# A two-layer decoder trunk on one core: merged parameter transfers, a moved tile of projections, and score levels placed one by one

## The chip, the core and the metric

The kernel runs on one core of a Trainium2 chip. Its time is the device time of one execution in microseconds (us). The core has TensorE (PE in the profile, its weight loads PEld), VectorE (DVE), ScalarE (ACT), GpSimd (POOL) and the SyncE queue (SP, or SPq where it issues transfers). They run side by side and wait for one another on semaphores.

## What is computed

The input is 256 tokens of width 1024, in float32. Two layers each do two things. First a token mixer: one input projection gives q, k, v, gates and a convolution input; gated linear attention in 4 heads (key width 64, value width 128) and a causal depthwise convolution of 31 taps over 512 channels run on these, and one output projection brings both back. Then a channel mixer: dense SwiGLU (inner width 2816) in layer 0, top-2-of-8 experts of the same size in layer 1. The reference, cut down:

```python
for l in range(2):
    h = rmsnorm(x, ln1_w[l])
    z = h @ w_in[l]                                   # q k v g gr ca cb
    log_a = log_sigmoid(gr @ w_gate_up[l] + b_gate[l]) / 16
    o = gla(q / 8, k, v, log_a)                       # decayed causal attention
    o = rmsnorm(o, gla_norm_w[l]) * silu(g)
    u = causal_dwconv(ca * sigmoid(cb), conv_w[l], conv_b[l])
    u = silu(layernorm(u, cn_w[l], cn_b[l]))
    x = x + concat(o, u) @ w_out[l]
    h = rmsnorm(x, ln2_w[l])
    x = x + (swiglu(h) if l == 0 else moe_top2_of_8(h))
return rmsnorm(x, final_norm_w)
```

## The kernel before

All weights come in units of 128x2048 float32 (1 MB), through eleven raw buffers. For each unit ScalarE makes the high part of every number (`hi`, line 611), VectorE the remainder (`lo`, line 1006), and TensorE multiplies three times (high by high, high by low, low by high). A unit of the input projection is 48 matmuls with 256 columns, in two halves of 24: halves by output channels (`channels`, lines 1731 to 1733) or by token tiles (`tokens_tile`, lines 1765 to 1767). In layer 0 the units come in the order V0, CA0, CB0, Q, K, V1, CA1, CB1, G0, G1; then come the four units of the output projection.

The order on each engine is written out by hand in one function `mixer(l)` for each engine; nothing reorders it.

At the start of layer 0 SP issues, one after the other, the tokens, the first unit, the narrow gate weights, the second unit, and then the small parameters: for each layer the taps (`tap_rows`) and five rows of vectors (`pv_rows`), one more row, then `wgu` and `rt_raw`, and behind these the unit of CB0 and all that follow. TensorE does tile 0 of V0, the narrow gate product (`narrow`), then turns the parameter rows into columns (`turn_params`, line 2080), which waits for all thirteen of these transfers, then tile 1 of V0 and CA0, with the gate logits (line 1888) between its halves. VectorE copies the turned parameters out (`taps`, `rt`, `pv`) and `gr_t`, which the gate logits wait for.

The attention scores are computed in nine levels, `level(0)` to `level(8)` (line 1985). Each level multiplies keys and queries that VectorE has scaled with decays (`decayed(n)`), in 8 to 16 small instructions with 64 rows of weights, into one of two pairs of PSUM banks; the levels 0 to 2 are read out by ScalarE (`coarse`), the others by VectorE (`level_read_out`), and level n+2 waits until level n is read. The levels stand between the projection units, mostly in pairs. Then follow the convolution on TensorE in 24 steps of two products (`conv`, line 1920), with `heads()` (scores by values), `turn_heads()` (line 1958) and the output projection (line 1804) with the layer norm's sums (lines 2061 and 2069) between its parts.

ScalarE places the convolution's result (`place`, line 729), VectorE adds the shifted half (`add_ahead`, line 1099), ScalarE squares the heads' output (`head_squares`, line 708), VectorE sums and gates it (`head_sums`, `head_gates`, lines 1173 and 1186); `turn_heads()` waits for that. One quarter of the channels is convolved by VectorE, tap by tap (31 taps, line 1131); `sum_groups(0)` (line 1114) waits for them, and TensorE's channel sums (line 2061) wait for it. A function of ScalarE that needs another table loads it; `preload` calls the function once on one number, so that the load comes early.

Of the kernel before, what the change touches and what calls it, by code (L numbers as in the profile page):

```python
# [34 lines left out]
def trunk(nc, x, ln1_w, w_in, w_gate_up, b_gate, gla_norm_w, conv_w, conv_b, cn_w, cn_b, w_out,  # L35
# [76 lines left out]
    with ctx:  # L112
# [26 lines left out]
        pv = sb("pv", [P, L, NPV])  # L139
# [19 lines left out]
        idle = sb("idle", [P, 48])  # L159
# [165 lines left out]


# [271 lines left out]
        def _(act):  # L598
# [46 lines left out]
            def mixer(l):  # L645
# [69 lines left out]
                def head_hi():  # L715

                    act.wait_ge(o_turned, l + 1)
                    for g in range(2):
                        act.activation(t_hi[:, 2 * g:2 * g + 2, :].rearrange("p h t -> p (h t)"), WB[g], ACT.Copy,
                                       scale=pv[:, l, PV_GN:PV_GN + 1]).then_inc(mix_hi, 1)  # L720

                def place(i):

                    act.wait_ge(conv_grouped, GROUPS_BEFORE[l] + i + 1)
                    c = ON_PE[l][i]
                    for h_ in range(2):
                        for j in range(2):
                            rows = slice(64 * h_ + 32 * j, 64 * h_ + 32 * (j + 1))
                            act.activation(acc[rows, c, :], conv_bank(l, i)[64 * j:64 * j + 32, T * h_:T * (h_ + 1)], ACT.Identity,
                                           bias=pv[rows, l, PV_CB + c:PV_CB + c + 1]).then_inc(conv_placed, 1)  # L730
# [8 lines left out]
                for k in range(KT):  # L739
                    act.activation(Difs[:, 0, k, :], YB[:, 1, T * k:T * (k + 1)], ACT.Abs,  # L740
                                   bias=pv[:, l, PV_BG + k:PV_BG + k + 1]).then_inc(gate_abs, 1)
# [10 lines left out]
                if l == 0:  # L752
# [29 lines left out]
                    gates()  # L782
                    place(0)
                    preload(ACT.Sqrt)
# [6 lines left out]
                else:  # L791
# [28 lines left out]
                    gates()  # L820
                    place(0)
                    preload(ACT.Sqrt)
# [16 lines left out]
                for t in range(TT):  # L839
                    act.wait_ge(c_scaled, TT * l + t + 1)  # L840
                    for c in range(CT):
                        act.activation(by_tile[t][:, c, :], acc[:, c, P * t:P * (t + 1)], ACT.Silu,
                                       scale=pv[:, l, PV_CW + c:PV_CW + c + 1], bias=pv[:, l, PV_CBB + c:PV_CBB + c + 1]).then_inc(c_silu, 1)
                    act.wait_ge(c_silu, CT * (TT * l + t + 1))
                    act.activation(t_hi[:, HEADS:HEADS + CT, P * t:P * (t + 1)], by_tile[t], ACT.Copy).then_inc(c_hi, 1)
# [152 lines left out]
        def _(dve):  # L998
# [83 lines left out]
            def mixer(l):  # L1082
# [35 lines left out]
                def conv(count):  # L1118

                    for chain, c, w in DVE_CONV[l][done[0]:done[0] + count]:  # L1120
                        dst = acc_odd[:] if chain != c else acc[:, c, :]
                        before_it = len([1 for a, _, k in DVE_CONV[l] if a == chain and k < w])
                        if w == 0:
                            dve.wait_ge(cu_ready, 2 * l + c // 2 + 1)
                            dve.tensor_scalar(dst, cu[:, c, 0:T], taps[:, l, 0, c:c + 1],
                                              pv[:, l, PV_CB + c:PV_CB + c + 1], ALU.mult, ALU.add).then_inc(conv_step[chain], 1)
# [63 lines left out]
                def head_lo(g):  # L1190

                    dve.wait_ge(mix_hi, 2 * l + g + 1)
                    dve.scalar_tensor_tensor(out=t_lo[:, 2 * g:2 * g + 2, :].rearrange("p h t -> p (h t)"),
                                             in0=WB[g], scalar=pv[:, l, PV_GN:PV_GN + 1],
                                             in1=t_hi[:, 2 * g:2 * g + 2, :].rearrange("p h t -> p (h t)").bitcast(F32),
                                             op0=ALU.mult, op1=ALU.subtract).then_inc(mix_lo, 1)
# [18 lines left out]
                if l == 0:  # L1215
# [3 lines left out]
                    dve.tensor_reduce(ident4[:], ident[:].rearrange("p (s j) -> p j s", s=4), AX, ALU.add).then_inc(ident4_ready, 1)  # L1219
# [4 lines left out]
                    dve.tensor_copy(pv[:].rearrange("p l c -> p (l c)"),  # L1224
                                    YB[:, 2, pv_at:pv_at + L * NPV]).then_inc(params_ready, 1)
# [3 lines left out]
                dve.tensor_copy(gr_t, YB[0:2 * RANK, 0, 0:T]).then_inc(gr_copied, 1)  # L1229
                lo(b + 5 if l else b + 2)  # L1230
                dve.wait_ge(logit_done, l + 1)
                dve.wait_ge(gate_abs, KT * (l + 1))
                for k in range(KT):
                    ins = dve.tensor_scalar(cum[:, k, :], YB[:, 1, T * k:T * (k + 1)], pv[:, l, PV_BG + k:PV_BG + k + 1], 0.0,
                                            ALU.add, ALU.min)
# [66 lines left out]
                else:  # L1302
# [33 lines left out]
                    add_ahead(0)  # L1336
                    head_sums(0)
# [5 lines left out]
                    conv(5)  # L1343
# [367 lines left out]
        def _(pe):  # L1711
# [169 lines left out]
            def mixer(l):  # L1881
# [132 lines left out]
                if l == 0:  # L2014
                    turn_params()
                    tokens_tile("V0", 1)
# [29 lines left out]
                conv(2)  # L2046
                level(8)
                conv(6)
# [26 lines left out]
            def turn_params():  # L2075

                pe.wait_ge(rows_ready, 16 * (6 * L + 1))
# [201 lines left out]
```

## Time and profile before

| | |
|---|---|
| median of 3 runs | 1210.83 us (1210.68 to 1210.93) |
| the profiled execution | 1211.27 us |
| its span, first to last instruction | 1209.4 us |
| mean granted clock of TensorE | 0.997 |
| TensorE busy | 1191.6 us (99% of the span) |
| VectorE, ScalarE, GpSimd busy | 966.9, 784.1, 93.9 us |

The span is shorter than the execution by 1.87 us, which lies around it. Busy time of TensorE is time in which a matmul was in the array; the starts of neighbouring matmuls tell more, since their ends overlap.

### The profile page before, as it was taken

How to read it: one execution, taken by the hardware profiler on the slowest of the kernel's cores; microseconds unless marked ns; L12 is line 12 of the kernel's file. 1: busy time of each engine (PE TensorE's matmuls, PEld its weight loads, DVE VectorE, ACT ScalarE, POOL GpSimd, SP SyncE). 2: the span in 40 equal slices, each digit the busy share in tenths (PEclk: the TensorE clock that was granted, in tenths of full speed). 3: DMA queues.
4: the chain of work that ended last, by engine and by line, in shares of the span. 5: the costliest groups of instructions: out<-in, count | busy, mean ns of one | idle time of the engine just before them, and what ended most of it. 6: DMA issues, size and time to landing. Idle time of an engine off the chain costs nothing.

```text
span 1209.4 us, 16633 instructions
## 1 busy us (share of the span) xinstructions
PE 1191.6 (99%) x6712; PEld 1020.5 (84%) x6712; DVE 966.9 (80%) x890; ACT 784.1 (65%) x693; POOL 93.9 (8%) x160
## 2 busy tenths in 40 slices
PE   8999999999999999999999999999999999999997
PEld 7997999999899788888888888888888888888885
DVE  4988664445667879899979879879889879979987
ACT  5857644334565757677677768668668668767764
POOL 8320000000122000000000000000000000000000
PEclk9999999999999999999999999999999999999999
DMA  8982555555557259999999999999999999999980
GB/s 246 354 247 73 192 174 180 197 181 179 204 176 242 67 190 360 387 369 390 378 368 392 374 377 385 375 377 386 377 387 374 383 383 372 379 386 374 395 331 37
DMA packets 185003, 362.78 MB, mean 300 GB/s; under 512 B 10568, under 2 KB 70746, under 8 KB 184922
## 3 DMA queue, kind: packets, MB, share of 16 engines
q1 hardware_dynamic: 178170, 343.22, 79.4%
q0 software_dynamic: 6736, 18.43, 4.3%
q8 instruction: 56, 0.92, 0.3%
q14 instruction: 25, 0.20, 0.1%
q10 hardware_dynamic: 16, 0.00, 0.0%
HBM read 350.64 MB, written 7.86 MB: 296 GB/s over the span
## 4 chain that ended last, share of the span: by engine, by line
PE 93%; DVE 3%; ACT 1%; SPq 1%; issue 1%; DMA 0%; ACTq 0%; DVEq 0%
PE YB L2215 18%; PE WBS L2194 13%; PE WBS L2196 13%; PE WBS L2195 13%; PE YB L1804 5%; PE WBS L1731 5%; PE WBS L1733 4%; PE WBS L1732 4%; PE YB L2206 2%; PE WBS L1765 2%; PE YB L2230 2%; PE WBS L1767 2%; PE WBS L1766 2%; PE YB L1985 1%; PE YB L1785 1%; PE YB L1731 1%
## 5 line engine op out<-in xcount | busy, mean ns | idle before, releaser
L1006 DVE TENSOR_TENSOR w_lo<-raw,w_hi 128x2048 fp32r<-128x2048 f32 x319 | 716.1, 2285 | 85.8 <-ACT w_hi L611 85.6
L611 ACT ACTIVATE w_hi<-raw 128x2048 fp32r<-128x2048 f32 x324 | 598.3, 1914 | 12.8 <-DMA raw<-in_w_in 8.4
L2194 PE MATMUL WBS<-w_hi,t_hi 128*128 128x512 f32 x704 | 279.0, 396 | 0.5 <-DVE w_lo L1006 0.5
L2196 PE MATMUL WBS<-w_hi,t_lo 128*128 128x512 f32 x704 | 275.1, 391 | 0.0
L2195 PE MATMUL WBS<-w_lo,t_hi 128*128 128x512 f32 x704 | 274.2, 389 | 0.0
L2194 PEld LDWEIGHTS WBS<-w_hi,t_hi 128*128 128x128 f32 x704 | 132.2, 188 | 29.5 <-issue 2.5
L2196 PEld LDWEIGHTS WBS<-w_hi,t_lo 128*128 128x128 f32 x704 | 132.1, 188 | 28.5
L2195 PEld LDWEIGHTS WBS<-w_lo,t_hi 128*128 128x128 f32 x704 | 132.4, 188 | 26.3
L1731 PE MATMUL WBS<-t_hi,w_lo 128*128 128x256 f32 x448 | 127.5, 285 | 0.0
L1732 PE MATMUL WBS<-t_hi,w_hi 128*128 128x256 f32 x448 | 126.8, 283 | 0.0
L1733 PE MATMUL WBS<-t_lo,w_hi 128*128 128x256 f32 x448 | 126.7, 283 | 0.0
L957 ACT ACTIVATE eT_hi<-YB 128x512 fp32r<-128x512 f32 (+1 forms) x48 | 27.1, 564 | 145.4 <-PE YB L2230 145.4
L2215 PE MATMUL YB<-w_hi,eT_hi 128*128 128x512 f32 x320 | 100.4, 395 | 0.3 <-DVE eT_lo L1655 0.3
L2215 PE MATMUL YB<-w_hi,eT_lo 128*128 128x512 f32 x320 | 99.2, 391 | 0.0
L2215 PE MATMUL YB<-w_lo,eT_hi 128*128 128x512 f32 x320 | 99.0, 390 | 0.0
L1731 PEld LDWEIGHTS WBS<-t_hi,w_lo 128*128 128x128 f32 x448 | 85.3, 191 | 1.3 <-issue 0.7
L1732 PEld LDWEIGHTS WBS<-t_hi,w_hi 128*128 128x128 f32 x448 | 85.4, 191 | 0.4
L1733 PEld LDWEIGHTS WBS<-t_lo,w_hi 128*128 128x128 f32 x448 | 85.4, 191 | 0.0
L2215 PEld LDWEIGHTS YB<-w_lo,eT_hi 128*128 128x128 f32 x320 | 60.1, 188 | 13.6
L2215 PEld LDWEIGHTS YB<-w_hi,eT_lo 128*128 128x128 f32 x320 | 60.1, 188 | 12.8
L2215 PEld LDWEIGHTS YB<-w_hi,eT_hi 128*128 128x128 f32 x320 | 59.4, 188 | 12.8 <-issue 0.7
L963 ACT ACTIVATE eg<-WBS 128x512 f32<-128x512 f32 (+1 forms) x48 | 26.9, 560 | 64.9 <-PE WBS L2196 64.9
(320 smaller groups left out, 1390.9 us busy)
## 6 DMA issues: line engine op xcount, KB each, us to landing
raw<-in_we_down SPq DMA_DIRECT2D x88, 1024.0 KB, 7.1
raw<-in_we_gate SPq DMA_DIRECT2D x80, 1024.0 KB, 6.8
raw<-in_we_up SPq DMA_DIRECT2D x80, 1024.0 KB, 6.8
raw<-in_w_in SPq DMA_DIRECT2D x19, 1024.0 KB, 5.8
raw<-in_wd_gate SPq DMA_DIRECT2D x11, 1024.0 KB, 5.3
raw<-in_wd_up SPq DMA_DIRECT2D x11, 1024.0 KB, 5.3
raw<-in_wd_down SPq DMA_DIRECT2D x11, 1024.0 KB, 4.9
raw<-in_w_out SPq DMA_DIRECT2D x8, 1024.0 KB, 9.3
```

The costliest lines, as they stand in the source:

```text
L611: act.activation(w_hi[:, hi_slot(n, item), :], raw[slot][:], ACT.Copy).then_inc(hi_ready, 1)
L957: act.activation(eT_hi[:, 0:w, :], YB[:, 3, 0:P * w].rearrange("p (f t) -> p f t", f=w), ACT.Copy).then_inc(eT_hi_ready, 1)
L963: act.activation(eg[:, 0:w], WB[c % 2][:, 0:w], ACT.Silu).then_inc(egate_ready, 1)
L1006: dve.tensor_tensor(w_lo[slot][:], raw[slot][:], w_hi[:, hi_slot(n, item), :].bitcast(F32), ALU.subtract).then_inc(lo_ready, 1)
L1731: pe.matmul(dst, lo[:, k, cols], t_hi[:, k, :], start=(k == 0), stop=False)
L1732: pe.matmul(dst, hi[:, k, cols], t_hi[:, k, :], start=False, stop=False)
L1733: ins = pe.matmul(dst, hi[:, k, cols], t_lo[:, k, :], start=False, stop=(k == KD - 1))
L1804: ins = pe.matmul(YB[:, 2 * t + half, :], a[:, k0 + k, tok], w[:, k, HALF * half:HALF * (half + 1)], start=(first and k == 0 and s), stop= ...
L2194: pe.matmul(bank, xs_hi[:, k0 + k, :], hi[:, k, :], start=start, stop=False)
L2195: pe.matmul(bank, xs_hi[:, k0 + k, :], lo[:, k, :], start=False, stop=False)
L2196: ins = pe.matmul(bank, xs_lo[:, k0 + k, :], hi[:, k, :], start=False, stop=stop)
L2215: ins = pe.matmul(YB[:, half, :], a[:, f, :], w[:, k, HALF * half:HALF * (half + 1)], start=(first and s), stop=(last and e))
```

## The change

Seven edits, all in the two mixers:

1. The parameters of both layers come in one transfer each: six transfers in place of twelve. `pv` has its columns in another order, and `param(...)` finds them.
2. In layer 0 TensorE does tile 1 of V0 before `turn_params()`, not after it.
3. VectorE makes `ident4` after `gr_t`, not before the other copies.
4. The levels 2 and 3 stand between the halves of CA1 and of CB1, and the levels 4 to 7 behind one half each of G0 and G1; level 8 follows level 7 directly.
5. The first eight convolution steps on TensorE stand together behind level 8, where two stood ahead of it.
6. The preload for `Sqrt` on ScalarE stands ahead of `place(0)`.
7. In layer 1, three of VectorE's last five taps stand behind `add_ahead(0)`, and two remain where five were.

`idle` grows from 48 to 64 columns. The core of the diff:

```diff
-            def small(l):
-                sp.dma_start(tap_rows[2 * TAPS * l:2 * TAPS * (l + 1), :], conv_w[l, :, 0:2 * P].rearrange("w (c p) -> w c p", p=P)).then_inc(rows_ready, 16)
+            def small():
+                sp.dma_start(tap_rows[0:2 * TAPS * L, :], conv_w[:, :, 0:2 * P].rearrange("l w (c p) -> (l w) c p", p=P)).then_inc(rows_ready, 16)
                 for src, at0, k in ((b_gate, PV_BG, KT), (conv_b, PV_CB, CT), (cn_w, PV_CW, CT), (cn_b, PV_CBB, CT), (gla_norm_w, PV_GN, 1)):
-                    r = l * NPV + at0
-                    sp.dma_start(pv_rows[r:r + k, :], src[l].rearrange("(c p) -> c p", p=P)).then_inc(rows_ready, 16)
+                    sp.dma_start(pv_rows[L * at0:L * (at0 + k), :], src.rearrange("l (c p) -> (l c) p", p=P)).then_inc(rows_ready, 16)
...
-                        for layer in range(L):
-                            small(layer)
+                        small()
...
                     gates()
+                    preload(ACT.Sqrt)
                     place(0)
-                    preload(ACT.Sqrt)
                     head_squares()
...
-                    dve.tensor_reduce(ident4[:], ident[:].rearrange("p (s j) -> p j s", s=4), AX, ALU.add).then_inc(ident4_ready, 1)
...
                 dve.tensor_copy(gr_t, YB[0:2 * RANK, 0, 0:T]).then_inc(gr_copied, 1)
+                if l == 0:
+                    dve.tensor_reduce(ident4[:], ident[:].rearrange("p (s j) -> p j s", s=4), AX, ALU.add).then_inc(ident4_ready, 1)
...
                     add_ahead(0)
+                    conv(3)
                     head_sums(0)
...
-                    conv(5)
+                    conv(2)
                     sum_groups(0)
...
                 if l == 0:
+                    tokens_tile("V0", 1)
                     turn_params()
-                    tokens_tile("V0", 1)
...
-                channels("CA1")
-                level(2)
-                level(3)
-                channels("CB1")
+                channels("CA1", between=lambda: level(2))
+                channels("CB1", between=lambda: level(3))
                 gates_tile(0, 0)
+                level(4)
                 gates_tile(0, 1)
-                level(4)
                 level(5)
                 gates_tile(1, 0)
+                level(6)
                 gates_tile(1, 1)
-                level(6)
                 level(7)
-                conv(2)
                 level(8)
-                conv(6)
+                conv(8)
                 heads()
...
-                pe.wait_ge(rows_ready, 16 * (6 * L + 1))
+                pe.wait_ge(rows_ready, 16 * 7)
```

## Rows read from the trace of the kernel before

**Rows 1.** The page, busy time of TensorE (us, share of span, instructions).

```profile
PE 1191.6 (99%) x6712; PEld 1020.5 (84%) x6712; DVE 966.9 (80%) x890; ACT 784.1 (65%) x693; POOL 93.9 (8%) x160
```

**Rows 2.** Waits of TensorE: us in total, times, longest.

```profile
PE YB L2080 <- DMA pv_rows<-in_ln_w: 2.8, 1, 2.8
```

**Rows 3.** Timeline of TensorE, layer 0, narrow product to CA0's first half (start, us).

```profile
16.16 0.28 PE L1743 MATMUL YB<-t_lo,gr_both 128*32 128x256 f32 x1
19.28 0.33 PE L2080 MATMUL YB<-ident,tap_rows 124*128 124x124 f32 x1 [2.83 <-DMA pv_rows<-in_ln_w]
19.71 0.39 PE L1765 MATMUL WBS<-w_hi,t_hi 128*128 128x256 f32 x1
24.18 0.28 PE L1731 MATMUL WBS<-t_hi,w_lo 128*128 128x256 f32 x1
...
26.94 0.28 PE L1733 MATMUL WBS<-t_lo,w_hi 128*128 128x256 f32 x1
```

**Rows 4.** Two stretches by windows: length, busy by engine, granted clock, DMA share, GB/s.

```profile
10.00:16.40 6.40, 6.19 (x49) 5.39 (x47) 4.35 (x8) 4.44 (x7) 5.48 (x18) 1.00 0.61 179
...
20.20:23.80 3.60, 3.60 (x20) 3.60 (x19) 0.78 (x4) 0.66 (x1) 1.75 (x4) 0.53 1.08 370
```

**Rows 5.** Timeline of the SP queue, the small transfers (start, us).

```profile
9.52 0.82 SPq L382 DMA_DIRECT2D tap_rows<-in_conv_w  x1
...
12.65 0.67 SPq L382 DMA_DIRECT2D tap_rows<-in_conv_w  x1
...
15.69 0.27 SPq L411 DMA_DIRECT2D pv_rows<-in_ln_w  x1
...
17.31 18.96 SPq L399 DMA_DIRECT2D raw<-in_w_in  x8
```

**Rows 6.** Timelines of ScalarE and VectorE, layer 0: CB0's unit and the gate chain.

```profile
23.14 1.92 ACT L611 ACTIVATE w_hi<-raw 128x2048 fp32r<-128x2048 f32 x1 [6.77 <-DMA raw<-in_w_in]
...
28.38 0.84 ACT L740 ACTIVATE Difs<-YB,pv 128x256 f32<-128x256 f32 x2 [1.81 <-PE YB L1888]
...
33.88 2.27 DVE L1006 TENSOR_TENSOR w_lo<-raw,w_hi 128x2048 fp32r<-128x2048 f32 x1
```

**Rows 7.** Timeline of TensorE, layer 0, the levels 4 and 5.

```profile
75.37 0.28 PE L1767 MATMUL WBS<-w_hi,t_lo 128*128 128x256 f32 x1
75.58 1.11 PE L1985 MATMUL YB<-qkE 64*128 64x64 f32 x16
76.52 1.06 PE L1985 MATMUL YB<-lnw 64*128 64x64 f32 x16
77.51 0.39 PE L1765 MATMUL WBS<-w_hi,t_hi 128*128 128x256 f32 x1
```

**Rows 8.** Timeline of VectorE, layer 0: the operand of level 5.

```profile
74.64 0.69 DVE L1167 TENSOR_TENSOR lnw<-qk,Difs 128x512 f32<-128x512 f32 x1
```

**Rows 9.** Timelines of ScalarE and VectorE, the ends of both mixers.

```profile
92.31 1.28 ACT L617 ACT_TABLE_LOAD   x1
...
396.75 1.28 DVE L1173 TENSOR_REDUCE o_ss<-qk 128x4 f32<-128x512 f32 x2 [1.55 <-ACT qk L708]
...
406.64 0.43 DVE L1114 TENSOR_TENSOR shifted<-acc 128x256 f32<-128x256 f32 x1
```

**Rows 10.** Timeline of TensorE, the ends of both mixers.

```profile
98.62 1.09 PE L1958 MATMUL WBS<-ident,qk 128*128 128x128 f32 x8 [0.54 <-DVE qk L1186]
...
101.98 0.70 PE L1804 MATMUL YB<-w_hi,t_hi 128*128 128x512 f32 x2
...
108.44 0.60 PE L2069 MATMUL WBS<-shifted,ones 128*128 128x128 f32 x3
...
400.85 1.09 PE L1958 MATMUL WBS<-ident,qk 128*128 128x128 f32 x8 [0.47 <-DVE qk L1186]
...
404.21 0.70 PE L1804 MATMUL YB<-w_hi,t_hi 128*128 128x512 f32 x2
...
411.82 2.05 PE L2069 MATMUL WBS<-shifted,ones 128*128 128x128 f32 x16 [0.39 <-ACT shifted L833]
```

More of the change, by code:

```diff
@@ L138, in trunk @@
         NPV = KT + 3 * CT + 1
-        pv = sb("pv", [P, L, NPV])
+        pv = sb("pv", [P, L * NPV])
         s_gr = ExitStack()
@@ L158, in trunk @@
         number = sb("number", [P, EXTRA, NE])
-        idle = sb("idle", [P, 48])
+        idle = sb("idle", [P, 64])
         s0 = ExitStack()
@@ L324, in trunk, with param @@
         PV_BG, PV_CB, PV_CW, PV_CBB, PV_GN = 0, KT, KT + CT, KT + 2 * CT, KT + 3 * CT
+        def param(l, at0, count, k=0):
+            return slice(L * at0 + count * l + k, L * at0 + count * l + k + 1)
         DVE_CONV = [[(w % 2 if ON_PE[l][0] == 1 else c, c, w) for w in range(TAPS) for c in range(ON_PE[l][0])] for l in range(L)]
@@ L719, in head_hi @@
                         act.activation(t_hi[:, 2 * g:2 * g + 2, :].rearrange("p h t -> p (h t)"), WB[g], ACT.Copy,
-                                       scale=pv[:, l, PV_GN:PV_GN + 1]).then_inc(mix_hi, 1)
+                                       scale=pv[:, param(l, PV_GN, 1)]).then_inc(mix_hi, 1)
                 def place(i):
@@ L729, in place @@
                             act.activation(acc[rows, c, :], conv_bank(l, i)[64 * j:64 * j + 32, T * h_:T * (h_ + 1)], ACT.Identity,
-                                           bias=pv[rows, l, PV_CB + c:PV_CB + c + 1]).then_inc(conv_placed, 1)
+                                           bias=pv[rows, param(l, PV_CB, CT, c)]).then_inc(conv_placed, 1)
                 if l:
@@ L740, in mixer @@
                     act.activation(Difs[:, 0, k, :], YB[:, 1, T * k:T * (k + 1)], ACT.Abs,
-                                   bias=pv[:, l, PV_BG + k:PV_BG + k + 1]).then_inc(gate_abs, 1)
+                                   bias=pv[:, param(l, PV_BG, KT, k)]).then_inc(gate_abs, 1)
                 act.wait_ge(gate_abs, KT * (l + 1))
@@ L820, in mixer @@
                     gates()
+                    preload(ACT.Sqrt)
                     place(0)
-                    preload(ACT.Sqrt)
                     head_squares()
@@ L842, in mixer @@
                         act.activation(by_tile[t][:, c, :], acc[:, c, P * t:P * (t + 1)], ACT.Silu,
-                                       scale=pv[:, l, PV_CW + c:PV_CW + c + 1], bias=pv[:, l, PV_CBB + c:PV_CBB + c + 1]).then_inc(c_silu, 1)
+                                       scale=pv[:, param(l, PV_CW, CT, c)], bias=pv[:, param(l, PV_CBB, CT, c)]).then_inc(c_silu, 1)
                     act.wait_ge(c_silu, CT * (TT * l + t + 1))
@@ L1125, in conv @@
                             dve.tensor_scalar(dst, cu[:, c, 0:T], taps[:, l, 0, c:c + 1],
-                                              pv[:, l, PV_CB + c:PV_CB + c + 1], ALU.mult, ALU.add).then_inc(conv_step[chain], 1)
+                                              pv[:, param(l, PV_CB, CT, c)], ALU.mult, ALU.add).then_inc(conv_step[chain], 1)
                         elif before_it == 0:
@@ L1193, in head_lo @@
                     dve.scalar_tensor_tensor(out=t_lo[:, 2 * g:2 * g + 2, :].rearrange("p h t -> p (h t)"),
-                                             in0=WB[g], scalar=pv[:, l, PV_GN:PV_GN + 1],
+                                             in0=WB[g], scalar=pv[:, param(l, PV_GN, 1)],
                                              in1=t_hi[:, 2 * g:2 * g + 2, :].rearrange("p h t -> p (h t)").bitcast(F32),
@@ L1223, in mixer @@
                                       ALU.mult).then_inc(router_ready, 1)
-                    dve.tensor_copy(pv[:].rearrange("p l c -> p (l c)"),
-                                    YB[:, 2, pv_at:pv_at + L * NPV]).then_inc(params_ready, 1)
+                    dve.tensor_copy(pv[:], YB[:, 2, pv_at:pv_at + L * NPV]).then_inc(params_ready, 1)
                 if l == 0:
@@ L1233, in mixer @@
                 for k in range(KT):
-                    ins = dve.tensor_scalar(cum[:, k, :], YB[:, 1, T * k:T * (k + 1)], pv[:, l, PV_BG + k:PV_BG + k + 1], 0.0,
+                    ins = dve.tensor_scalar(cum[:, k, :], YB[:, 1, T * k:T * (k + 1)], pv[:, param(l, PV_BG, KT, k)], 0.0,
                                             ALU.add, ALU.min)
```

## The prediction

> **What bounds the kernel.** I read the page first: TensorE is busy for 1191.6 of 1209.4 us [rows 1], so only its idle time, its clock and its instruction stream count. The list of its waits is led by one of 2.8 us before the parameter rows are turned [rows 2]; of the others that this change touches, the two before the heads are turned, 0.54 and 0.47 [rows 10], are the largest. The timeline around the first shows a second loss, which no list of waits has: after the gap the matmuls of V0's second tile start slowly. I then followed the queues that feed this place (SP, ScalarE, VectorE), and last the ends of both mixers, line by line. TensorE has no wait of note in the dense layer or the experts, and transfers there are issued when TensorE frees a buffer, so what is saved in the mixers should arrive at the end whole.
>
> **The start of layer 0 (edits 1 to 3).** Before: the last narrow matmul starts at 16.16, the turning at 19.28 after an idle 2.83, V0's tile 1 at 19.71, CA0 at 24.18 [rows 3]. That is 8.02 us from the narrow product to CA0. CA0's first 24 matmuls start from 24.18 to 26.94, 23 steps, 0.12 each [rows 3]. So a tile of 24 should take 2.88, and about 0.10 for the change of operand, 2.98; V0's tile 1 took 4.47. [...]
>
> After: tile 1 of V0 needs nothing that is not there (its unit and both token tiles are split before the narrow product runs), so it follows at 16.41 and ends at about 19.39. Then come the two transposes, 0.43 as before (19.28 to 19.71), and CA0 at 19.83, with 0.10 more behind its first matmul, which tile 1 bore before. So CA0 is 24.18 - 19.83 - 0.10 = 4.25 us earlier, if the rows are in by 19.39. They were in by 19.28 with thirteen transfers, so the move alone fills the wait. Bounds: 2.8 if the slow clock comes all the same, 4.4 if no operand change costs anything.
>
> What has to follow by 4.25 us? First the parameter copies: the turned rows reach VectorE at 19.8, the three copies and `gr_t` take about 1.0 us together with `ident4` now behind them (0.38, moved out of this chain), and the logits want `gr_t` at 22.8. Covered by 1.9 us; `ident4` itself is wanted only some 30 us later. Second the unit of CB0. Its split on ScalarE starts at 23.14 after a wait of 6.77 for the transfer [rows 6], which SP issued at 17.31 [rows 5], 5.8 us earlier. With CB0 due on TensorE at 26.9 instead of 31.2, and the gate chain's ScalarE work (first `Abs`, 28.38 [rows 6]) due at 28.38 - 4.25 = 24.1, the unit must be split (1.92) and the `Exp` table be loaded (1.28 and 0.2) by 24.1: it must land by about 20.7. Here the merged transfers matter. SP is held by the first layer's six from 9.52 to 12.65 and by the second's from 12.65 to 15.69 [rows 5]. Each merged transfer carries twice the rows, yet the issue time goes hardly by size: 0.82 and 0.67 for 62 rows of taps, 0.25 to 1.01 for one to four rows. I take 3.1 us saved for the second six less 0.2 for the longer ones: 2.9, so CB0's unit is issued at 14.4 and lands at 20.2. It is in time with 0.5 us to spare, and the later units, 2.9 us earlier too, stay ahead of their use (a unit is used in 5.9 us and lands about every 3). Bounds for the saving: 3.1 (size is free) and 0 (an issue takes twice as long for twice the rows).
>
> [...]
>
> If the unit lands late, what comes next is the gate chain: from `Abs` at 28.38 to the end of Q's `lo` (33.88 + 2.27 = 36.15 [rows 6]) is 7.77 us, and Q's first matmul was at 37.06, so TensorE has 0.91 us of slack at Q, and beyond it pays one for one. The rest of the layer hangs on work that moves with this chain; the VectorE queue from 31.9 to 68.9 is full without a gap but starts earlier too, and the first level had 3.7 us of slack to its operand.
>
> **The levels one by one (edit 4).** Price of one more change of operand: the last token matmul starts at 75.37 and level 4 at 75.58, 0.21 where a step is 0.12: 0.09 more. Level 5 starts 0.94 later, the next projection 1.93 after level 4, and its second matmul another 0.22 on, 0.10 more than a step [rows 7]. Level 5 itself took 0.99 against 0.94. So each island more costs 0.19 to 0.24. The pairs 2 and 3, 4 and 5, 6 and 7 are split: three islands more, 0.6 to 0.7 a layer. Level 8 joins level 7, and the first convolution steps are not split (edit 5): eight instructions took 1.02 there against 0.91 at the pace of the others, and level 8 1.09 against 0.94 to 0.99, so 0.1 to 0.2 back. Net 0.45 a layer, 0.9 in both; bounds 0.3 (nearly all hidden) and 1.5 (each island twice as dear, the nearest other row being the transposes' 0.43).
>
> Do the levels now wait for their operands? Level 5 is the tightest: in the old times it now starts at about 76.5, and its operand is made from 74.64 to 75.33 [rows 8], 1.2 us before. Level 3 moves later, level 2 finds its operand 2.8 us ahead (0.94 of idle VectorE in layer 1 goes). Level 6 gets three microseconds more. The read-outs are behind their levels, so each is due earlier and none is in the way. What does this edit buy? The last read-out (line 1211) comes about 1 us earlier against TensorE, since level 8 stands ahead of all the convolution.
>
> **The end of layer 0 (edit 6).** The table load of 1.28 at 92.31 [rows 9], with its one-element call 1.5, sat between placing and squaring; it goes into 4.66 us in which ScalarE was idle ahead of `place(0)`. Squares could start at 93.2 (placing ends 92.25, the heads' product at 93.1) instead of 93.82. VectorE, a microsecond earlier from the read-out on, ends its taps at 91.7 and `add_ahead(0)` at 92.8 instead of 94.5, so the sums start at 93.7, not 94.5. The gating ends about 97.8, and TensorE wants it at 98.08: the 0.54 of [rows 10] go. Value 0.54, bounds 0.2 and 0.54. Behind it nothing else in layer 0 waits.
>
> **The end of layer 1 (edits 6 and 7).** Here `add_ahead(0)` is bound by placing (done at 394.6), so it ends 0.15 earlier, at 395.05; three taps of 0.4 fill 395.1 to 396.3, where VectorE was idle for 1.55 [rows 9]; the sums start at 396.36, not 396.75. So 0.39 of the 0.47 wait [rows 10] goes. Then VectorE has two taps and not five before `sum_groups(0)`: its first sum, at 406.64 [rows 9], comes at about 405.1. What that was worth shows against layer 0, whose VectorE had no taps there: from the first output matmul to the squares' sums took 108.44 - 101.98 = 6.46 in layer 0 and 411.82 - 404.21 = 7.61 in layer 1 [rows 10]. The 1.15 are three short waits for VectorE and ScalarE, and I take 1.06 of them as gone, since a half `lo` still ends just when the first sum is ready. Sum 1.45, bounds 0.8 and 1.6.
>
> **The sum.** 4.25 + 0.54 + 1.45 - 0.9 = 5.3 us. The profiled execution, span 1209.4 and 1.87 around it, becomes 1204.1 and 1205.9. The median of the runs lies 0.44 below the profiled execution, so 1210.83 - 5.3 = 1205.5.
>
> **The rivals.** (a) The merged issues save next to nothing on SP: CB0's unit starts its split at 23.14 as before. `Abs` then starts at 26.6, not 24.1, 2.5 late; Q's slack of 0.91 takes its part, and 1.6 is lost: 1207.1. [...] For it speaks that taps are many short rows; against it, that one row was issued in 0.25 as four were. 8 in 100. (b) The slow clock comes all the same, because the first 16 us with their many small transposes are thin and not only the gap is: 1.49 back, 1207.0. Against it: the clock was 1.00 from 10 to 16.4 us, behind those transposes [rows 4]. 7 in 100. (c) Slower than before: the merged rows land late, as fewer and longer transfers with the next unit issued close behind them. TensorE waits at the turning, one for one, and at 2.8 of wait the slow clock of 1.5 comes too; it decides from a wait of 3.8 us, that is rows in at 23.2, almost 4 us later than now. At 5 us of wait it is 1205.5 + 5 + 1.5 = 1212.0. Against it: the last row landed within 3.6 us of its issue with thirteen in the queue. 3 in 100. (d) The gain is lost further on, say since a unit or a level is late where I see slack: about 1210. 4 in 100.
>
> **The numbers.** The main case has 78 in 100, its own range 1204.3 to 1206.9. (a) and (b) lie at up to 1207.1. The range of 8 in 10 is 1204.2 to 1207.6. About 0.2% (2.4 us) is what a measurement of this kernel can tell from no change. Faster by over that is below 1208.4: the main case, (a), (b), 0.92 with a little off for surprises; the same 0.05, mostly (d); slower 0.03.
>
> **What would show it.** Right: no wait before line 2080, a granted clock of 1.00 all through 20 to 24 us, CA0 at 19.8; CB0's unit split from 20 and its issue at 14.4; no wait before line 1958 in layer 0 and under 0.15 in layer 1; 6.5 us from the first output matmul to line 2069 in layer 1; each lone level between two projection halves 1.13 from last to first start. Wrong: an idle TensorE at CB0 or Q (then edit 1 gave less), at a level (then VectorE is late), or a slow clock elsewhere.

## The result, and the profile after

The changed kernel takes 1203.28 us (median, 1203.12 to 1203.36, 4 runs), the kernel before 1210.76 beside it: a ratio of 0.9941, 95% interval 0.9924 to 0.9958. It is faster, as forecast, but by 7.5 us where 5.3 were forecast, and it lies below the range (1204.2 to 1207.6).

The page of the changed kernel (busy time by engine) answers to [rows 1], and its list of TensorE's waits to [rows 2]:

```profile
PE 1187.9 (99%) x6712; PEld 1019.9 (85%) x6712; DVE 966.3 (80%) x890; ACT 784.2 (65%) x693; POOL 94.2 (8%) x160
```

```profile
PE YB L1995 <- POOL ones L482: 2.0, 1, 2.0
PE WBS L1876 <- DVE h L1030: 0.9, 3, 0.4
PE WBS L2194 <- DVE w_lo L1008: 0.5, 1, 0.5
```

The wait of 2.8 for the rows is gone, and the two before the heads are turned [rows 10] are not listed any more. The instructions are the same 6712, yet busy time fell by 3.7.

TensorE's timeline of the start, the end of the narrow product to CA0 (answers to [rows 3]):

```profile
15.78 0.28 PE L1746 MATMUL YB<-t_lo,gr_both 128*32 128x256 f32 x1
15.90 0.27 PE L1768 MATMUL WBS<-w_hi,t_hi 128*128 128x256 f32 x1
...
18.77 0.27 PE L2080 MATMUL YB<-ident,tap_rows 124*128 124x124 f32 x1
18.97 0.25 PE L2080 MATMUL YB<-ident,pv_rows 38*128 38x38 f32 x1
19.15 0.39 PE L1734 MATMUL WBS<-t_hi,w_lo 128*128 128x256 f32 x1
```

CA0 starts at 19.15 where it was 24.18: 5.03 earlier. Its windows, in the columns of [rows 4], show no slow stretch:

```profile
10.00:16.00 6.00, 6.00 (x51) 5.65 (x50) 3.93 (x8) 4.03 (x6) 5.21 (x16) 1.00 0.94 236
16.00:20.00 4.00, 4.00 (x34) 3.79 (x33) 3.04 (x5) 0.11 (x1) 3.60 (x7) 1.00 1.04 345
20.00:24.00 4.00, 4.00 (x30) 3.47 (x29) 1.84 (x3) 3.34 (x4) 3.37 (x6) 1.00 1.10 353
```

The SP queue (answers to [rows 5]) and ScalarE at CB0's unit (to [rows 6]):

```profile
8.69 0.83 SPq L386 DMA_DIRECT2D tap_rows<-in_conv_w  x1
9.57 0.82 SPq L388 DMA_DIRECT2D pv_rows<-in_b_gate  x1
...
11.79 0.27 SPq L413 DMA_DIRECT2D pv_rows<-in_ln_w  x1
...
13.41 7.38 SPq L402 DMA_DIRECT2D raw<-in_w_in  x4
```

```profile
20.63 1.92 ACT L613 ACTIVATE w_hi<-raw 128x2048 fp32r<-128x2048 f32 x1 [4.52 <-DMA raw<-in_w_in]
...
23.97 0.82 ACT L742 ACTIVATE Difs<-YB,pv 128x256 f32<-128x256 f32 x2
```

The six merged transfers hold SP for 3.10 (8.69 to 11.79), as one layer's six did before (3.13), so the second six are saved whole. CB0's unit is issued 3.90 earlier, but its split starts only 2.51 earlier, 7.22 after the issue where it was 5.83 ([rows 5] and [rows 6]). `Abs` still has no wait.

A lone level on TensorE between two projection halves, with the matmul ahead of it and the one behind:

```profile
53.90 0.28 PE L1736 MATMUL WBS<-t_lo,w_hi 128*128 128x256 f32 x1
54.10 1.11 PE L1988 MATMUL YB<-qkE 64*128 64x64 f32 x16
55.14 0.39 PE L1734 MATMUL WBS<-t_hi,w_lo 128*128 128x256 f32 x1
```

1.24 pass from the last to the first projection start, where 1.13 were forecast. At the ends of the mixers (answers to [rows 10]) the turning and the squares' sums start without a wait:

```profile
93.97 0.55 PE L1961 MATMUL WBS<-ident,qk 128*128 128x128 f32 x3
...
103.83 0.82 PE L2069 MATMUL WBS<-shifted,ones 128*128 128x128 f32 x5
...
396.20 0.66 PE L1961 MATMUL WBS<-ident,qk 128*128 128x128 f32 x4
...
406.01 0.60 PE L2069 MATMUL WBS<-shifted,ones 128*128 128x128 f32 x3
```

Set beside the trace of before, such starts give a lead at each point, start before less start after. A lead compares two single executions, so it also holds what differs by chance between them: the last narrow matmul, ahead of all that the leads are meant to price, started at 15.78 where it was 16.16, which is 0.38 of each lead. This is the view that settles the case:

| point on TensorE | before | after | lead | step |
|---|---|---|---|---|
| level 0, layer 0 | 54.51 | 49.55 | 4.96 | +4.96 start |
| heads, layer 0 | 90.24 | 85.99 | 4.25 | -0.71 levels |
| heads turned, layer 0 | 98.62 | 93.97 | 4.65 | +0.40 |
| squares' sums, layer 0 | 108.44 | 103.83 | 4.61 | -0.04 |
| level 0, layer 1 | 356.81 | 351.94 | 4.87 | +0.26 dense layer |
| heads, layer 1 | 392.54 | 388.38 | 4.16 | -0.71 levels |
| heads turned, layer 1 | 400.85 | 396.20 | 4.65 | +0.49 |
| squares' sums, layer 1 | 411.82 | 406.01 | 5.81 | +1.16 |
| first turning of an expert | 461.00 | 455.21 | 5.79 | -0.02 |
| the same, last expert | 1119.81 | 1112.07 | 7.74 | +1.95 |
| late in the last expert | 1192.23 | 1184.16 | 8.07 | +0.33 |

But for the dense layer's 0.26, up to the experts these are the steps that were forecast, each some tenths off (the start by 0.7). In the dense layer and then evenly through eight experts, where no edited line is, another 2.5 come (0.26, 1.95 and 0.33). Grouped by line and shape from 430 us to the end, the second product of the experts shows where. Before:

```profile
L2215 PE MATMUL YB<-w_hi,eT_hi 128*128 128x512 f32 x320 | 100.4, 395 | 0.3 <-DVE eT_lo L1655 0.3
L2215 PE MATMUL YB<-w_hi,eT_lo 128*128 128x512 f32 x320 | 99.2, 391 | 0.0
L2215 PE MATMUL YB<-w_lo,eT_hi 128*128 128x512 f32 x320 | 99.0, 390 | 0.0
```

After:

```profile
L2215 PE MATMUL YB<-w_hi,eT_hi 128*128 128x512 f32 x320 | 99.4, 392 | 0.3 <-DVE eT_lo L1658 0.3
L2215 PE MATMUL YB<-w_lo,eT_hi 128*128 128x512 f32 x320 | 98.7, 390 | 0.0
L2215 PE MATMUL YB<-w_hi,eT_lo 128*128 128x512 f32 x320 | 98.5, 389 | 0.0
```

The same code and shapes, 1 to 3 ns less each: 298.6 - 296.6 = 2.0 us. What differs is an address. `idle` grew by 16 columns, 64 bytes in every partition, and all tensors allocated behind it (the experts' turned activations `eT_hi` and `eT_lo`, the dense layer's `dT_hi`, `h`, the scores and more) moved by 64 bytes; the weights `w_hi` and `w_lo` and the split tokens stand ahead of it and did not.

### The profile page after: what moved, and what is told of

Same layout as the page of the kernel before. It is cut to its first block, busy times and chain, and to the rows that moved or that the text cites. A ratio compares the mean times of both kernels' runs of the same rounds, so it can differ in the third digit from the quotient of the medians.

```text
span 1201.4 us, 16627 instructions
## 1 busy us (share of the span) xinstructions
PE 1187.9 (99%) x6712; PEld 1019.9 (85%) x6712; DVE 966.3 (80%) x890; ACT 784.2 (65%) x693; POOL 94.2 (8%) x160
## 3 DMA queue, kind: packets, MB, share of 16 engines
q0 software_dynamic: 6736, 18.43, 4.4%
## 4 chain that ended last, share of the span: by engine, by line
PE 95%; DVE 3%; ACT 1%; issue 1%; DMA 0%; ACTq 0%; DVEq 0%
PE YB L2215 18%; PE WBS L2194 13%; PE WBS L2196 13%; PE WBS L2195 13%; PE YB L1807 6%; PE WBS L1734 5%; PE WBS L1736 4%; PE WBS L1735 4%; PE YB L2206 2%; PE WBS L1768 2%; PE WBS L1769 2%; PE WBS L1770 2%; PE YB L2230 2%; PE YB L1788 1%; PE YB L1988 1%; PE WBS L1923 1%
```

## The experiments

Ratios are to the kernel before, with 95% intervals; leads are read as in the table above. Each run's time is the median.

**e1_whole.** The changed kernel once more, with no edit.

> The changed kernel again, unaltered, timed beside the kernel before on one chip. The two traces differ by 5.8 us at the experts' start (439.83 against 434.05) and by 8.0 at the end; the 2.2 us grow evenly over the eight experts, where no instruction was changed. Theory 'another chip': the two profiles are from different chips that differ by 0.3% in rate; on one chip the gain is what the mixers gave, 5.6 to 6.0 us. Rival 'the experts run faster': the gain is 7.5 us here too, and the experts of this run take 767.3 us or less from their start to the end of the span.

1203.56 (5 runs), 0.9939 [0.9925, 0.9952], 7.0 faster by medians; its leads are 4.91 at level 0, 5.79 at the first expert and 7.67 at the last. The surplus is the kernel's own.

**e2_idle64.** The kernel before with the buffer alone.

```diff
-        idle = sb("idle", [P, 48])
+        idle = sb("idle", [P, 64])
```

> The kernel before with idle at 64 columns and nothing else: every tensor allocated behind it lies 64 bytes per partition further on. Theory 'another chip': no change, within 0.3 us of before. Rival 'the experts run faster because their tensors moved': about 2.2 us faster, all of it in the experts.

1207.79 (10 runs), 0.9976 [0.9967, 0.9986], 2.8 faster by medians. In its trace the lead grows by 0.29 in the dense layer (-0.39 to -0.10) and by 1.93 from the first to the last expert (-0.07 to 1.86), the growth of the changed kernel. The buffer is the missing term.

**e12_whole48.** The converse: all seven edits, `idle` at 48.

```diff
-        idle = sb("idle", [P, 64])
+        idle = sb("idle", [P, 48])
```

> The changed kernel with idle left at 48 columns. Theory: 2.3 us slower than the changed kernel in the traces, 2.0 of it in the experts and 0.3 ahead of them; the time, 1205.6 to 1205.9, is what the seven edits alone give, against 1205.5 forecast. Rival 'chance of the run': as the changed kernel.

1205.91 (5 runs), 0.9962 [0.9948, 0.9976]. Its lead is 5.19 at the squares' sums of layer 1, 5.18 at the first expert and 5.16 at the last: no growth. The seven edits are worth 4.7 by medians (1210.65 beside it), near the 5.3 forecast and inside the range; 2.35 (against e1) to 2.6 (against the changed kernel's first runs) come with the buffer.

**e3_start_only.** Edits 1 to 3 of the change's diff as they stand there, `idle` at 48.

> Edits 1 to 3 alone (merged transfers, tile 1 of V0 ahead of the turning, ident4 later). The trace of the changed kernel has CA0 5.0 us earlier where 4.25 was forecast: 0.31 because V0 itself starts earlier. My forecast: 4.25 faster. By the trace of after: 4.9 to 5.0, if the earlier V0 comes from the change and not from the run; 4.4 to 4.7 if it is chance.

1206.47 (5 runs), 0.9965 [0.9952, 0.9979]. That is 4.1 by medians. In the trace the lead is 4.94 at the gate logits and 4.8 from there to the end; 0.38 of it stand already at the last narrow matmul (15.78). The start was sized at 4.25, between the two measures: the profiled execution of before lay 0.44 above its median.

**e5_move_only.** Edit 2 alone.

```diff
                 if l == 0:
+                    tokens_tile("V0", 1)
                     turn_params()
-                    tokens_tile("V0", 1)
```

> Edit 2 alone: tile 1 of V0 ahead of the turning, with twelve transfers as before. My working: the idle 2.8 and the slow clock of 1.5 go (4.25), but CB0's unit is still issued behind twelve small transfers, its split starts near 23 us while the gate chain wants ScalarE from 24.1, and TensorE loses 1.6 at Q: 2.7 faster. Rival 'merging brings nothing': 4.2 or more, as in the start alone (4.1 by the medians, 4.8 by the traces).

1208.93 (10 runs), 0.9983 [0.9973, 0.9992], 1.9 faster by medians where 2.7 was expected. The clock stays at 1.00 from 16 to 24 us and the lead is 3.89 at the gate logits, but only 1.65 behind Q. (In this execution the last narrow matmul started late, at 16.84; counted from there the two are 4.57 and 2.33.) Two of TensorE's waits say why, one at CB0 and one at Q:

```profile
PE WBS L1731 <- DVE w_lo L1006: 1.1, 1, 1.1
...
PE YB L1731 <- DVE w_lo L1006: 0.7, 1, 0.7
```

In this execution SP issued CB0's unit at 18.43 and ScalarE began to split it at 24.19. The move without the merge turns the wait for rows into one for a unit.

**e6_merge_only.** Edits 1 and 3, without the move.

```diff
-                        for layer in range(L):
-                            small(layer)
+                        small()
```

> Edits 1 and 3 alone: merged transfers, but the turning still ahead of tile 1 of V0. The rows land about 3 us earlier, near 16.2, just when the narrow product ends: TensorE waits 0 to 0.6 us and not 2.8, and the slow clock does not come. Then this alone is worth about as much as edits 1 to 3 together, 3.8 to 4.8 faster. Rival 'the fixed time of a transfer, not the issues, sets the landing': the wait shrinks by 0.3 only and the slow clock stays, under 0.6 faster.

1207.37 (8 runs), 0.9974 [0.9963, 0.9984], 3.5 faster by medians and a lead of 3.9, 3.6 when counted from the last narrow matmul (15.88). TensorE still waits for the rows, but 0.7 and not 2.8:

```profile
PE YB L2082 <- DMA pv_rows<-in_ln_w: 0.7, 1, 0.7
```

No slow stretch follows this short gap (one execution). Merging is the larger part. By medians it is worth 3.5 alone, moving 1.9 alone, both 4.1; by leads counted from the last narrow matmul 3.6, 2.3 and 4.4.

**e7_levels_only.** Edits 4 and 5 alone.

```diff
-                channels("CA1")
-                level(2)
-                level(3)
-                channels("CB1")
+                channels("CA1", between=lambda: level(2))
+                channels("CB1", between=lambda: level(3))
...
-                conv(2)
                 level(8)
-                conv(6)
+                conv(8)
```

> Edits 4 and 5 alone. In the trace of the changed kernel they cost 0.7 us a layer before the heads' product; they bring the last read-out some 0.4 earlier. Alone: 0.9 to 1.4 slower in the traces, with the waits before the heads' turning a little shorter. Forecast in the prediction: 0.9 slower, less what the waits give back.

1211.87 (10 runs), 1.0006 [0.9996, 1.0016]: the sign is not settled by its times. In its trace the lead is -0.68 at the heads of layer 0, and falls by 0.71 more to those of layer 1 (-0.60 to -1.31). Next to nothing comes back at the turnings, 0.06 and 0.00. The trace thus has the cost that the times leave open.

**e8_ends_only.** Edits 6 and 7 alone.

```diff
+                    preload(ACT.Sqrt)
                     place(0)
-                    preload(ACT.Sqrt)
...
                     add_ahead(0)
+                    conv(3)
...
-                    conv(5)
+                    conv(2)
```

> Edits 6 and 7 alone. The waits before the heads' turning (0.54 and 0.47) should all but go and the three short waits before the squares' sums in layer 1 (1.06): 1.5 to 2.0 faster in the traces, since without the levels alone the last read-out comes 0.4 later. If edit 4 is what makes room for them: under 1.0.

1209.89 (10 runs), 0.9992 [0.9982, 1.0001], 1.0 faster by medians, which its interval does not settle either. Its trace gains nothing at the turning of layer 0 (1.93 to 1.94), but 0.31 at that of layer 1 and 1.10 more by the squares' sums. The 1.93 that it has at the start are no effect of the edits: 0.32 stand at the last narrow matmul already, and this execution had the gap of 2.7 and yet no slow stretch behind it, in the windows' columns:

```profile
16.00:19.00 3.00, 0.28 (x3) 0.14 (x1) 2.35 (x1) 0.28 (x1) 2.75 (x4) 1.00 0.54 62
20.00:24.00 4.00, 4.00 (x36) 4.00 (x35) 0.55 (x3) 1.20 (x1) 1.86 (x5) 1.00 1.09 368
```

**e4_pairs_kept.** The changed kernel without edits 4 and 5, that is with the diff of e7_levels_only taken back.

> The changed kernel without edits 4 and 5: the levels stand in pairs and the first convolution steps are split as before. Theory 'islands cost and buy little': the levels cost 0.7 us a layer in the trace of after, and the waits at the ends of the mixers go without them too, thanks to the preload and the taps, save 0.1 to 0.3 a layer; so this is 0.8 to 1.3 us faster than the changed kernel. Rival 'they pay for themselves': the waits before the heads' turning come back in full (0.5 a layer) and it is within 0.4 us of the changed kernel.

1202.35 (5 runs), 0.9931 [0.9917, 0.9944]: 1.2 faster than the changed kernel beside it (e1_whole), and the lowest median of all. No lead is lost at the levels (5.03 at level 0 and at the heads of layer 0), nothing is won at the turning of layer 0 (5.04, where a wait of 0.5 is listed), 0.33 and 1.11 at the end of layer 1. So the single levels cost 0.71 in each layer, and what edits 4 and 5 give back is the room for edit 6 in layer 0 (0.40) and 0.16 to 0.2 in layer 1. The next run tells which of the two makes the room.

**e11_pairs_joined.** e4_pairs_kept with the levels 6, 7 and 8 together and the eight convolution steps behind them.

```diff
                 level(7)
-                conv(2)
                 level(8)
-                conv(6)
+                conv(8)
```

> The changed kernel with the levels in pairs as before, but level 8 directly behind level 7 and the first eight convolution steps unsplit (edit 5 without edit 4). Theory: one island less, 0.2 a layer, and the last read-out comes 1 us earlier, so some of the waits before the heads' turning (0.54 in layer 0 with the pairs kept) goes: 0.4 to 1.0 faster than the pairs kept. Rival: level 8 now waits for the read-out of level 6, which ends as level 7 does, 0.1 to 0.7 a layer, and the gain is nil.

1202.50 (4 runs), 0.9934 [0.9918, 0.9951], no gain. A level now waits for a bank to be read:

```profile
PE YB L1988 <- DVE att L1213: 1.0, 2, 0.5
```

So the two steps ahead of level 8 cover a read-out. The lead falls by 0.43 at the levels of each layer (4.77 to 4.34 in layer 0), and 0.60 comes back by the heads' turning of layer 0 (4.34 to 4.94), whose wait is gone from the list. So it is edit 5, level 8 ahead of all the convolution, that makes the room for edit 6; the single levels of edit 4 keep level 8 from waiting for its bank, at their own price.

**e9_idle80.** The kernel before, `idle` at 80: 64 bytes more than in e2_idle64.

```diff
-        idle = sb("idle", [P, 48])
+        idle = sb("idle", [P, 80])
```

> The kernel before with idle at 80 columns: the tensors behind it start 128 bytes further on than before, so again in the middle of a 128-byte line, where 64 columns put them at the start of one. Theory 'start of the 128-byte line': the experts take as long as in the kernel before (lead growing by less than 0.1 us from the first expert to the last), where 64 columns gained 2.0 there. Rival 'any move away from the old place' or 'the chip': 2 us gained again.

1214.70 (6 runs), 1.0034 [1.0021, 1.0046]: about 4 slower, which neither theory had. The lead falls by 0.89 in the dense layer (0.09 to -0.80) and by 2.69 from the first to the last expert. A start on a multiple of 128 bytes or off it is thus not the whole rule.

**e10_pad_et, e13_pad_et128, e14_pad_et192, e15_pad_et256.** In the kernel before, 64, 128, 192 and 256 bytes of padding ahead of `eT_hi`; of what the products read, only `eT_hi`, `eT_lo` and the selection matrices move.

```diff
+        se("beside_eT", [P, 16])
         eT_hi = se("eT_hi", [P, 4, P], F32R)
```

> The kernel before with 64 bytes laid ahead of eT_hi: in the experts, eT_hi, eT_lo, sel and selT start on a 128-byte line, everything of the mixers and of the dense layer and eg, eact and xg stay in its middle. Theory 'the stationary operand of the down projection': most of the 2.0 us, 1.6 to 2.0, is gained in the experts and nothing ahead of them. Rival 'the operands of VectorE and ScalarE or xg and eact': under 0.5.

> The kernel before with 128 bytes (32 columns) of padding ahead of the high part of the experts' turned activations, so that this tensor, its low part and the selection matrices behind it start at the same addresses as with `idle` at 80 columns (64 bytes past a multiple of 128), and all else stays. Theory A (only whether these operands start on a multiple of 128 bytes counts): as before, 1210.7 and 395, 391 and 390 ns in the experts' last product. Theory B (the exact address of these operands counts): as with `idle` at 80, 396 to 398 ns and about 2.6 slower, 1213.3. Theory C (with `idle` at 80 another tensor ahead of them made the loss): as before, 1210.7.

> The same with 192 bytes of padding; the operands start on the next multiple of 128 (of 512 too). Theory A: as with 64 bytes of padding, 1209.1, and 392, 390 and 389 ns. Theory B has no number: any step in the experts' last product away from 392, 390 and 389 ns speaks for it, a smaller one would show a still better address, a larger one that the cost rises with the address.

> The same with 256 bytes of padding, 64 bytes past a multiple of 128 again. Theory A: as before, 1210.7. Theory B: a third value for a start 64 bytes off, neither that of before (395, 391, 390 ns) nor that of 128 bytes of padding; if the cost rises with the address, slower than 1213.3.

They gave 1209.07 (10 runs), 0.9985 [0.9975, 0.9994]; 1214.78 (7 runs), 1.0034 [1.0022, 1.0046]; 1213.52 (9 runs), 1.0026 [1.0015, 1.0037]; and 1211.01 (10 runs), 1.0003 [0.9993, 1.0013]: by medians 1.6 faster, 3.9 slower, 2.6 slower and 0.1 slower. In none of them does the lead change in the dense layer by more than 0.03, where `idle` at 80 columns cost 0.89. The same group with 128 bytes of padding:

```profile
L2216 PE MATMUL YB<-w_hi,eT_hi 128*128 128x512 f32 x320 | 101.4, 398 | 0.3 <-DVE eT_lo L1656 0.3
L2216 PE MATMUL YB<-w_hi,eT_lo 128*128 128x512 f32 x320 | 100.7, 396 | 0.0
L2216 PE MATMUL YB<-w_lo,eT_hi 128*128 128x512 f32 x320 | 100.6, 395 | 0.0
```

With 256 bytes every mean of before is back, and the lead stays within 0.03 over the experts. The pattern so far repeats after 256 bytes, and "a multiple of 128" fails at 192.

**e16_shift128, e17_shift128_idle80.** Is it the place of the activations, or their place relative to the weights? In e16 a buffer of 128 bytes stands ahead of all tensors, so all move together; in e17 `idle` has 80 columns as well, so the weights move by 128 and the activations by 256.

```diff
+        sb("ahead", [P, 32])
         s_raw = ExitStack()
```

> The kernel before with a buffer of 128 bytes ahead of all others, so that every tensor, weights and turned activations alike, moves by 128 bytes and their places relative to one another stay. Theory A (the place of the experts' turned activations in a stretch of 256 bytes counts, by itself): 398, 396 and 395 ns in the experts' last product as with 128 bytes of padding, and all products of the dense layer and of the experts' first two weights, whose operands move too, change their duration; at least 2.6 slower, 1213.5 or more. Theory B (the place of the two operands of a product relative to each other counts): as before, 395, 391 and 390 ns, 1210.8.

> The kernel before with 128 bytes ahead of all tensors and `idle` at 80 columns: the weights and the split tokens move by 128 bytes, the experts' turned activations by 256, to a place that was worth the same as the old one. Theory A, if only the activations' place counts: the experts' last product as before, 395, 391 and 390 ns. Theory B: the activations stand 128 bytes further from the weights, as with 128 bytes of padding, 398, 396 and 395 ns, and 1213.5. A third, C (the place of the weights, as the operand that streams, counts too): another number again, and in both of these runs the products of the dense layer and of the experts' first weights leave their 396, 391 and 389 ns.

e16 gave 1209.97 (10 runs), 0.9994 [0.9984, 1.0004]:

```profile
L2216 PE MATMUL YB<-w_hi,eT_hi 128*128 128x512 f32 x320 | 100.4, 395 | 0.3 <-DVE eT_lo L1656 0.3
L2216 PE MATMUL YB<-w_hi,eT_lo 128*128 128x512 f32 x320 | 99.3, 391 | 0.0
L2216 PE MATMUL YB<-w_lo,eT_hi 128*128 128x512 f32 x320 | 98.9, 390 | 0.0
```

and e17 1214.60 (8 runs), 1.0030 [1.0019, 1.0040]:

```profile
L2216 PE MATMUL YB<-w_hi,eT_hi 128*128 128x512 f32 x320 | 101.4, 398 | 0.3 <-DVE eT_lo L1656 0.3
L2216 PE MATMUL YB<-w_lo,eT_hi 128*128 128x512 f32 x320 | 100.6, 395 | 0.0
L2216 PE MATMUL YB<-w_hi,eT_lo 128*128 128x512 f32 x320 | 100.6, 395 | 0.0
```

In e16 the activations stand at the place that was dear with 128 bytes of padding, and cost what they did before; in e17 they stand at a place that was worth the old one, and are dear. Both go with the distance between the two operands, as theory B had it, and theory A falls twice. The dense layer says the same: its lead falls by 0.93 in e17 (0.48 to -0.45), as in e9, and not at all in e16.

## Why the prediction was wrong in its size and right in its way

**The step that failed** is the sum: 4.25 + 0.54 + 1.45 - 0.9 has no term for "`idle` grows from 48 to 64 columns". I took the buffer as a place for the results of preloads, off every path, and did not ask what is allocated behind it. It measured 0.26 in the dense layer and 2.28 in the experts by the leads, 2.35 to 2.6 as the difference of medians between the whole kernel at 64 and at 48 columns. The bounds had no room for it. Nor could the rows I read have sized it: in the kernel before, one layout alone is seen.

**The start** was 4.96 by the lead, not 4.25, above the bound of 4.4, and 4.1 by the medians of e3. Tile 1 of V0 followed the narrow product within 0.12, at once, where I gave it 0.25; tile 1 and the two transposes took 0.11 and 0.05 less than I gave them; and in the traces shown the narrow product itself ended 0.38 earlier (15.78 against 16.16). That last part is not shown to come from the change: the last narrow matmul starts at 15.69 to 16.07 in the traces with merged transfers and at 15.84 to 17.53 in those without. The forecast for the slow clock held: V0's tile 1 took 4.47 before, 1.49 over 2.98, at a granted clock of 0.53 from 20.2 to 23.8 [rows 4], and after the change the clock is 1.00 all through 10 to 24 us. So did those for tile 1 (2.87 measured against 2.98) and for SP (CB0's unit issued at 13.41; 17.31 - 13.41 = 3.9, of which the queue itself saved 3.1 and an earlier beginning 0.8). What I had wrong here is the way from the issue to the split: I took 5.8 and it was 7.22. The issue came 1.0 ahead of my 14.4, so the two errors offset in part, by luck: the split started at 20.63 where I had 20.2, against a limit of 20.7. The gate chain is 4.4 earlier and not 4.9 as TensorE is, and 0.40 of Q's slack of 0.91 is left (its `lo` ends at 31.71, its first matmul starts at 32.11). Rival (a) is out: the six merged issues held SP for 3.10, 0.5 each, and CB0's split starts at 20.63, not at 23.14. Rival (b) is out by the windows, (c) by the turning without a wait, and (d) by the leads.

**The levels one by one** were sized at 0.45 a layer and cost 0.71 in each. The mechanism stands: three islands more. The price of an island was too low. It is read so: from the last projection start ahead to the second behind, a lone level takes 1.24 + 0.22 and a pair 2.14 + 0.22 (77.51 - 75.37 in [rows 7]), less two steps of 0.12 each 1.22 and 2.12. Two lone ones are 2.44, so 0.32 an island and not 0.19 to 0.24. Three of them are 0.96, less the 0.1 to 0.2 of the joined convolution 0.8.

**The end of layer 0** gave 0.40 of 0.54, and only together with edits 4 and 5: e8 and e4 have the preload moved and gain nothing there. I had named both conditions (the table load out of the way, and VectorE a microsecond earlier from the last read-out on) and put the value at the one; it belongs to the two together. By e11 the second comes from edit 5. Edits 4 and 5 net to a loss of 0.3 in this layer and 0.5 in the other.

**The end of layer 1** gave 0.49 + 1.16 = 1.65, of which 1.44 are there with the pairs kept: the 1.45 forecast, for the reason given. The rows of VectorE in the changed kernel show it, the three taps, the sums behind them without idle time, and the first group sum at 400.80, 5.84 earlier than in [rows 9]:

```profile
390.91 0.48 DVE L1133 SCALAR_TENSOR_TENSOR acc<-cu,taps,acc 128x256 f32<-128x256 f32 x1
...
392.10 1.27 DVE L1175 TENSOR_REDUCE o_ss<-qk 128x4 f32<-128x512 f32 x2
...
400.80 0.42 DVE L1116 TENSOR_TENSOR shifted<-acc 128x256 f32<-128x256 f32 x1
```

**The sum again**, by the leads: 4.96 - 0.71 + 0.40 - 0.04 + 0.26 - 0.71 + 0.49 + 1.16 - 0.02 + 1.95 + 0.33 = 8.07 of the profiled execution. Without the buffer's 0.26 and 2.28 (1.95 and 0.33) that is 5.53, against 5.3 forecast. That it comes so near is in part luck: the start gave 0.7 more than its term, the levels took 0.5 more than theirs, and the ends were 0.14 under and 0.20 over. By medians the whole is 7.5 and the seven edits alone 4.7 (e12), less than by leads, since the profiled execution of before lay above its median.

**What stays open.** The runs show that the activations' place counts relative to what is allocated ahead of `idle`, the weights among it, and not by itself, and that 256 bytes bring the durations back; they don't show why. No view has the reads of the on-chip memory. Nor do they show that the weights are the partner: the buffers where transfers land, the tokens and all else ahead of `idle` kept their places relative to the weights in every run, so another tensor of these may be the one that counts. And the distance may not be the whole rule: at the same steps the dense layer's second product has other means than the experts' (table below), though by the sizes of the tensors ahead of them its turned activations lie 12288 bytes, 48 times 256, ahead of the experts' (an estimate: both groups taken to start at one place). Only the steps 0 and 128 of that table were each seen at more than one place of the activations themselves, and only the second products of 128x512, of the dense layer and the experts, changed enough to read.

## What to carry to other kernels

Treat a change in a buffer's size, even of one that nobody reads, as an edit of every tensor behind it (here 64 bytes were worth 2.35 to 2.6 us): compare mean durations of unchanged products by line and shape. Where the lead grew evenly through untouched code here, by 1.95 over the experts, the waits listed for their second product were the same 0.3 before and after. Here the queue time of small transfers went by their number (3.13 for six, 3.10 for six with twice the rows), so merge them before reordering around them, and reorder afterwards: here each alone gave less than both (3.5 and 1.9 against 4.1). A score level standing alone between two runs of projection matmuls cost about 0.3 us more than one paired with another (0.71 a layer for three of them, what joining the convolution saved taken off), so keep such islands paired unless an operand is late.

## What the runs showed of the hardware beyond that

**The distance between operands.** The step is how many bytes a run's edit put between the weights (the 128x512 operand in the profile's rows) and the experts' turned activations (the 128x128 operand) beyond what lies between them in the kernel before, modulo 256, since with 256 bytes (e15) the means of before were back. It is added up from the sizes in the edits alone: 64 bytes for 16 columns. The three products of the experts' second weight (line 2215 of the kernel before, 320 of each: high by high, low activations by high weights, high activations by low weights) took on average as in the table. Beside them stands the dense layer's second product of 128x512 (line 1804 of the kernel before, 72 of each), from the runs that moved its turned activations by the same step.

| step | ns, experts | ns, dense layer | runs |
|---|---|---|---|
| 0 | 395, 391, 390 | 391, 392, 392 | before, e3, e12, e15, e16 |
| 64 | 392, 389 to 390, 389 to 390 | 391, 390, 390 (not e10) | after, e2, e10 |
| 128 | 398, 395 to 396, 395 to 396 | 396, 395, 396 (not e13) | e9, e13, e17 |
| 192 | 399, 393, 396 | | e14 |

By the sums of the three rows of the experts' profile that is 296.6 us (after), 298.6 (before) and 302.7 (e13): 6.1 from the best layout to that of e13. No run shows the cause.

**The slow clock after a gap is no certainty.** After a wait of 1.9 to 2.8 for the rows the granted clock from 20 to 24 us was 0.50 (e13) to 0.68 (e16) in nine profiled executions, and 1.00 in two (e8 after 2.7, e14 after 2.5). After 0.7 (e6) and after none (after, e5) no slow stretch followed. The times agree: runs of the kernel before lie between 1209.0 and 1213.4, while those of each of after, e1, e3, e4, e6, e11 and e12 lie within 0.9.
